# Attention blocks laid out by position: gathered corner keys and a 576-column score group

## The diff under test

The rows are laid out by position: the meta tokens are the first 16 rows of the sequence and no block of their own, so that a core's query blocks begin 16 rows into a key block, and their last 16 queries reach into the first 32 keys of the next block. Those keys, for the four query blocks of a set, are gathered side by side in one extra tile of 128 keys (KXM, KXF), and their values in another (VXM, VXF). One matmul of 64 columns (4 x 16 queries) covers them. The block of its own that held the meta tokens falls away from each set. The three groups near the diagonal, of 1024 columns each, become two of 1024 and one of 576 (256 + 256 + 64), and the 576-column group is put second in the set (third where M is 0). ScalarE's exponential reads only the columns of the group. GpSimd copies the gathered keys and makes three selects for the 576-column group; the SyncE queue gathers the values. For branch 2, eight rows of KXF and QXF mark which gathered block is later than the query's, by a score of minus infinity; the query's own cumulative gate takes one row. The angles of the owned rows are computed by themselves, and the sums of gates are transposed in 4 steps less.

```diff
...
+HEADS_OF_BLOCKS = -1
...
-    K_TOK[_c] = [(128 * _b, 512), (128 * _b + 512, 512)]
+    K_TOK[_c] = [(128 * _b, 512), (128 * _b + 512, 512 if _c < 3 else 416)]
     V_BLK[_c] = [(_b, 4), (_b + 4, 4)]
-CUM_STEPS = 17
+CUM_STEPS = 13
...
 def score_groups(M):
 
-    full = [(b, 512, 0, False) for b in range(8 * M)]
-    p = [(1 + 2 * (4 * M + mm), 2 + 2 * (4 * M + mm)) for mm in range(4)]
-    groups = [[(b, 512 * j, 512, 0, False) for j, (b, _, _, _) in enumerate(full[k:k + 2])] for k in range(0, 8 * M, 2)]
-    groups.append([(p[0][0], 0, 512, 0, False), (p[0][1], 512, 512, 0, True)])
-    groups.append([(8 * M, 0, 512, 0, False), (p[1][0], 512, 384, 128, False), (p[3][0], 896, 128, 384, False)])
-    groups.append([(p[1][1], 0, 384, 128, True), (p[3][1], 384, 128, 384, True),
-                   (p[2][0], 512, 256, 256, False), (p[2][1], 768, 256, 256, True)])
+    groups = [[(b, 0, 512, 0, False), (b + 1, 512, 512, 0, False)] for b in range(0, 8 * M, 2)]
+    d = 8 * M
+    groups.append([(d, 0, 512, 0, False), (d + 1, 512, 512, 0, True)])
+    groups.append([(d + 2, 0, 384, 128, False), (d + 6, 384, 128, 384, False), (d + 3, 512, 384, 128, True), (d + 7, 896, 128, 384, True)])
+    narrow = [(d + 4, 0, 256, 256, False), (d + 5, 256, 256, 256, True), (HEADS_OF_BLOCKS, 512, 64, 0, True)]
+    groups.insert(1 if M else 2, narrow)
     return groups
+
+
+def group_cols(G):
+    return max(c0 + n for blk, c0, n, off, diag in G.blocks)
...
     def urhs(c, M):
-        return uT[:, c, 128:T].rearrange("p (m two t) -> p m two t", two=2, t=128)[:, 4 * M:4 * M + 4, 1, :]
+        return uT[:, c, 16:16 + 2 * NOWN].rearrange("p (m two t) -> p m two t", two=2, t=128)[:, 4 * M:4 * M + 4, 1, :]
...
+    def block_heads(tile, M):
+        first = (8 * M + 2) * 128 - 224
+        return tile[:, first:first + 1024].rearrange("p (m t) -> p m t", t=256)[:, :, 224:256]
+
+    def row_tails(tile, M):
+        return tile[:, M * 512:(M + 1) * 512].rearrange("p (m t) -> p m t", t=128)[:, :, 112:128]
...
-                c0 = 0 if own(blk) else 256
+                if own(blk):
+                    for c in range(8):
+                        te.matmul(PJX[b][:, 0:256], lhsT=uT[:, c, blk * 128 - 112:blk * 128 + 16], rhs=WL[:, c, 0:256], start=(c == 0), stop=(c == 7))
                 for c in range(8):
-                    t = te.matmul(PJX[b][:, c0:432], lhsT=uT[:, c, blk * 128:(blk + 1) * 128], rhs=WL[:, c, c0:432], start=(c == 0), stop=(c == 7))
+                    t = te.matmul(PJX[b][:, 256:432], lhsT=uT[:, c, blk * 128:(blk + 1) * 128], rhs=WL[:, c, 256:432], start=(c == 0), stop=(c == 7))
                 t.then_inc(*pe_done.up(("lat", blk)))
...
+        rows, rows_x = (128, 128) if G.mla else (68, 72)
...
         for blk, c0, n, off, diag in G.blocks:
-            for p, u in made[G.mla, G.pair, "k", key_class(blk)]:
+            bank, at = c0 // 512, c0 % 512
+            for p, u in made[G.mla, G.pair, "k", G.M if blk == HEADS_OF_BLOCKS else key_class(blk)]:
                 qt.wait_ge(*copied(p, u))
-            bank, at = c0 // 512, c0 % 512
+            if blk == HEADS_OF_BLOCKS:
+                qt.wait_ge(pool_done, ("kx", G.mla, G.pair, G.M))
+                t = te.matmul(ST[s][:, bank, at:at + n].rearrange("p (m t) -> p m t", t=16), lhsT=(KXM if G.mla else KXF)[G.head][0:rows_x, G.M * 128:(G.M + 1) * 128],
+                              rhs=row_tails(query_tile(G), G.M)[0:rows_x],
+                              start=True, stop=True)
...
         for j, (blk, c0, n, off, diag) in enumerate(G.blocks):
+            if blk == HEADS_OF_BLOCKS:
+                for p, u in made[G.mla, G.pair, "v", G.M]:
+                    qt.wait_ge(*copied(p, u))
+                qt.wait_ge(vx_in[G.mla, G.M], (G.pair, "all"))
+                t = te.matmul(row_tails(OP[G.slot_o], 0), lhsT=(VXM if G.mla else VXF)[:, G.M, G.head * 64:G.head * 64 + 128],
+                              rhs=PT[G.n % 4][:, c0:c0 + n].rearrange("p (m t) -> p m t", t=16),
+                              start=False, stop=(G.last and j == last))
+                continue
...
-                ae.activation(out=PT[it.n % 4], in_=ST[it.n % 2][:, :, :].rearrange("p a b -> p (a b)"), func=AF.Exp,
+                ae.activation(out=PT[it.n % 4][:, 0:group_cols(it)], in_=ST[it.n % 2][:, :, :].rearrange("p a b -> p (a b)")[:, 0:group_cols(it)], func=AF.Exp,
                               scale=float(MLA_SCALE if it.mla else FOX_SCALE)).then_inc(*exp_done.up(it.n))
...
-
-        halves = (CST[:, :, 0:16], CST[:, :, 16:32])
+    def vector_angles(step, own_rows):
+
+        ang, kt, out, pos, n = (ANGQ, KTQ, CS4, posq_t, 16) if own_rows else (ANG, KT, CST, pos_t, NB)
+        name = "angleq" if own_rows else "angle"
...
-            vector_angles(step)
+            vector_angles(step, False)
+        for step in range(14):
+            vector_angles(step, True)
...
             b0, nb = p.i
+            if p.pair:
+                qv.wait_ge(vx_in[p.mla, p.c], (p.pair - 1, "all"))
+            pv = out.rearrange("p (b k v) -> p b k v", b=4, v=64)
+            if b0 + nb == NB:
+                nb -= 1
+                heads = (VXM if p.mla else VXF)[96:128, 3, :].rearrange("p (k v) -> p k v", v=64)
+                if not p.pair:
+                    qv.wait_ge(pool_done, "vxones_m" if p.mla else "vxones_f")
+                vector_copy(heads[:, 0:3:2, :], pv[0:32, nb, :, :], ("vx", u))
             tile = (VM if p.mla else VF)[:, b0:b0 + nb, :].rearrange("p b (k v) -> p b k v", v=64)
...
+
+    def pool_block_heads(p):
+        if pool_last:
+            qg.wait_ge(pool_done, pool_last[-1])
+        qg.wait_ge(*copied(p, p.uses[0][0]))
+        for h in range(2):
+            out = (KXM if p.mla else KXF)[h][0:64, p.c * 128:(p.c + 1) * 128].rearrange("p (m j) -> p m j", j=32)
+            ge.tensor_copy(out=out, in_=block_heads(key_tile(p.mla, h), p.c)[0:64]).then_inc(*pool_done.up(("kx" if h else "kx0", p.mla, p.pair, p.c)))
+
+    def pool_later_blocks(hi):
+
+        kx = KXF[hi][64:72, :].rearrange("p (m a j) -> p m a j", a=4, j=32)
+        qx = QXF[hi][64:72, :].rearrange("p (m a t) -> p m a t", a=4, t=128)
+        qg.wait_ge(pool_done, pool_last[-1])
+        ge.memset(kx, 1.0).then_inc(*pool_done.up(("kxones", hi)))
+        qg.wait_ge(pool_done, ("kxones", hi))
+        ge.affine_select(out=kx, in_=kx, pattern=[[0, 4], [-1, 4], [0, 32]], compare_op=ALU.is_equal, fill=0.0, base=-4,
+                         channel_multiplier=1).then_inc(*pool_done.up(("kxrows", hi)))
+        qg.wait_ge(pool_done, ("kxrows", hi))
+        ge.memset(qx, MINUS_INF).then_inc(*pool_done.up(("qxinf", hi)))
+        qg.wait_ge(pool_done, ("qxinf", hi))
+        ge.affine_select(out=qx, in_=qx, pattern=[[0, 4], [-1, 4], [0, 128]], compare_op=ALU.is_ge, fill=0.0, base=-5,
+                         channel_multiplier=1).then_inc(*pool_done.up(("qxrows", hi)))
+        qg.wait_ge(pool_done, ("qxrows", hi))
+        ge.memset(QXF[hi][64:68, :], 1.0).then_inc(*pool_done.up(("qones", hi)))
+        pool_last.append(("qones", hi))
...
+            if i - 3 in early and early[i - 3].kind == "k" and early[i - 3].i == K_TOK[early[i - 3].c][-1]:
+                pool_block_heads(early[i - 3])
...
-        at = [c0 for blk, c0, n, off, diag in G.blocks if diag]
+        at = [c0 for blk, c0, n, off, diag in G.blocks if diag and blk != HEADS_OF_BLOCKS]
         if len(at) == 1:
             p = PT[G.n % 4][:, at[0]:at[0] + 128].unsqueeze(1)
         else:
-            p = PT[G.n % 4].rearrange("p (a b) -> p a b", b=128)[:, 0:7:3, :]
+            p = PT[G.n % 4].rearrange("p (a b) -> p a b", b=128)[:, 4:8:3, :]
         qg.wait_ge(exp_done, G.n)
         if pool_last:
             qg.wait_ge(pool_done, pool_last[-1])
+        if group_cols(G) == 576:
+            heads = PT[G.n % 4][:, 512:576].rearrange("p (m r) -> p m r", r=16)
+            ge.affine_select(out=heads, in_=heads, pattern=[[32, 4], [1, 16]], compare_op=ALU.is_ge, fill=0.0, base=0,
+                             channel_multiplier=-1).then_inc(*pool_done.up(("mask0", G.n)))
+            ge.affine_select(out=p, in_=p, pattern=[[0, len(at)], [1, 128]], compare_op=ALU.is_ge, fill=0.0, base=16,
+                             channel_multiplier=-1).then_inc(*pool_done.up(("mask1", G.n)))
+            qg.wait_ge(pool_done, ("mask0", G.n))
+            ge.affine_select(out=heads, in_=heads, pattern=[[-32, 4], [0, 16]], compare_op=ALU.is_ge, fill=0.0, base=0,
+                             channel_multiplier=1).then_inc(*pool_done.up(("mask", G.n)))
+        else:
+            ge.affine_select(out=p, in_=p, pattern=[[0, len(at)], [1, 128]], compare_op=ALU.is_ge, fill=0.0, base=16,
+                             channel_multiplier=-1).then_inc(*pool_done.up(("mask", G.n)))
         pool_last.append(("mask", G.n))
-        ge.affine_select(out=p, in_=p, pattern=[[0, len(at)], [1, 128]], compare_op=ALU.is_ge, fill=0.0, base=0,
```

(116 more changed lines are left out.)

64 lines of the change are left out of this document (33 added, 31 removed).

## The computation

```python
u = rmsnorm(h, pre_norm_g)                  # h = 16 meta tokens + 4096 tokens, 1024 wide
cq, ckv, k_pe, z_mla, fq, fk, fv, f_logit, z_fox, gate_a, gate_b = split(u @ w_in)
# branch 1 (MLA, 16 heads): q from rmsnorm(cq), k and v from rmsnorm(ckv), rotary part of 32
o_mla = causal_attention(q_m, k_m, v_mla, 1/sqrt(96))
y_mla = (o_mla * silu(z_mla)) @ w_br_mla
# branch 2 (forgetting attention, 16 heads of 64): logits + cum[t] - cum[s]
cum   = cumsum(log_sigmoid(f_logit + b))
o_fox = causal_attention(fq, fk, fv, 1/8, cum)
y_fox = (o_fox * silu(z_fox)) @ w_br_fox
mixed = (sigmoid(gate_a) * y_mla + sigmoid(gate_b) * y_fox) @ w_out
out   = h + rmsnorm(mixed, post_norm_g)     # without the meta tokens
```

## Where the time went without the edit

| | us |
|---|---|
| median of 3 executions (1993.3 to 2081.8) | 1994.46 |
| the profiled execution | 1992.83 |
| span of its slowest core (cores: 1985.0 to 1991.8) | 1991.8 |
| TensorE matmul busy (share of span) | 1853.5 (93%) |
| ScalarE busy | 1338.0 (67%) |
| VectorE busy | 920.4 (46%) |
| GpSimd busy | 463.8 (23%) |
| TensorE busy from 800 to 1100 us, 300 us | 294.87 |
| TensorE busy from 100 to 200 us, 100 us (the preamble) | 66.07 |

### One profiled run, no edit

One profiled execution on the slowest core, in us unless ns is written; L12 is line 12 of the kernel. 1 busy time (PEld: TensorE's weight loads), 2 busy tenths in 40 slices (PEclk: granted clock), 3 DMA queues, 4 the chain that ended last, 5 costly groups with the idle time before them and its releaser, 6 DMA issues.

```text
span 1991.8 us, 34429 instructions; the slowest of 8 cores (1985.0 to 1991.8 us)
## 1 busy us (share of the span) xinstructions
PE 1853.5 (93%) x11239; PEld 948.9 (48%) x11239; DVE 920.4 (46%) x1523; ACT 1338.0 (67%) x1569; POOL 463.8 (23%) x735
## 2 busy tenths in 40 slices
PE   2666999999999999999999999999999999999998
PEld 1443555454445544554554455445454544444443
DVE  4565435544544464446344634454454433221227
ACT  3785667777877787778778867787788777511123
POOL 4675102211211121122111111211121112102432
PEclk9897999999999999999999999999999999999999
DMA  5642001000110010001101000100010022066318
GB/s 148 166 125 39 25 4 28 19 8 7 27 18 6 6 27 18 6 12 22 18 6 27 9 15 9 27 16 9 6 30 8 6 62 66 7 137 111 49 28 289
DMA packets 47085, 82.07 MB, mean 41 GB/s; under 512 B 10816, under 2 KB 24640, under 8 KB 46720
## 3 DMA queue, kind: packets, MB, share of 16 engines
q1 hardware_dynamic: 32016, 56.43, 9.2%
q0 software_dynamic: 14896, 23.43, 7.7%
HBM read 85.17 MB, written 18.11 MB: 52 GB/s over the span
## 4 chain that ended last, share of the span: by engine, by line
PE 79%; DVE 7%; issue 4%; ACT 3%; DMA 3%; POOL 2%; SPq 0%; DVEq 0%; ACTq 0%; POOLq 0%
PE ST L637 21%; PE OP L654 21%; PE PJ L591 6%; PE PJ L586 5%; PE PJ L566 5%; PE PJ L595 3%; DVE REGM L845 3%; PE OP L699 2%; PE ST L701 2%; PE PJ L701 2%; PE ST L699 2%; PE PJ L507 2%; PE PJ L580 1%; ACT PTR L812 1%; PE ST L716 1%
## 5 line engine op out<-in xcount | busy, mean ns | idle before, releaser
L812 ACT ACTIVATE PTR<-ST 128x1024 bf16<-128x1024 f32 x1152 | 1148.2, 1023 | 371.3 <-PE ST L637 351.8
L845 DVE CAST REGF<-PJ 64x512 bf16<-64x512 f32 (+2 forms) x280 | 183.0, 654 | 402.3 <-PE PJ L586 173.5
L654 PE MATMUL OP<-PTR,REGF 128*128 128x512 bf16 (+3 forms) x1344 | 343.2, 348 | 20.1 <-POOL PTR L1225 10.1
L637 PE MATMUL ST<-REGM 128*128 128x512 bf16 (+3 forms) x1344 | 346.1, 351 | 5.8 <-ACT PTR L812 4.6
L637 PE MATMUL ST<-REGF 68*128 68x512 bf16 (+3 forms) x1344 | 343.6, 348 | 4.2 <-ACT PTR L812 2.6
L654 PE MATMUL OP<-PTR,REGM 128*128 128x512 bf16 (+3 forms) x1344 | 344.9, 350 | 0.4 <-DVE SM L990 0.3
L1225 POOL TENSOR_SCALAR_AFFINE_SELECT PTR<-PTR 128x128 bf16<-128x128 bf16 (+1 forms) x256 | 104.1, 407 | 721.8 <-ACT PTR L812 717.4
L654 PEld LDWEIGHTS OP<-PTR,REGF 128*128 128x128 bf16 x1344 | 123.5, 97 | 149.6 <-issue 29.6
L654 PEld LDWEIGHTS OP<-PTR,REGM 128*128 128x128 bf16 x1344 | 126.0, 98 | 125.9 <-issue 5.5
L637 PEld LDWEIGHTS ST<-REGF 68*128 68x128 bf16 x1344 | 115.9, 97 | 129.4 <-issue 43.9
L845 DVE CAST REGM<-PJ 64x512 bf16<-64x512 f32 (+3 forms) x253 | 162.7, 653 | 30.0 <-PE PJ L580 16.8
(11 more groups left out here) (168 smaller groups left out, 1626.4 us busy)
## 6 DMA issues: line engine op xcount, KB each, us to landing
REGF<-xl SPq DMA_DIRECT2D x33, 512.0 KB, 3.9
WT<-w_grp POOLq DMA_DIRECT2D x56, 256.0 KB, 5.3
og_rows<-SM SPq DMA_DIRECT2D x64, 128.0 KB, 1.7
REGM<-xl SPq DMA_DIRECT2D x16, 512.0 KB, 5.7
out<-REGF SPq DMA_DIRECT2D x22, 256.0 KB, 3.5
REGM<-og_rows SPq DMA_DIRECT2D x8, 512.0 KB, 9.0
REGF<-og_rows SPq DMA_DIRECT2D x8, 512.0 KB, 16.9
out<-SM SPq DMA_DIRECT2D x10, 256.0 KB, 3.2
```

The costliest lines, as they stand in the source:

```text
L637: t = te.matmul(ST[s][:, bank, at:at + n], lhsT=key_block(G, blk)[0:rows, :], rhs=query_tile(G)[0:rows, G.M * 512 + off:(G.M + 1) * 512], ...
L654: t = te.matmul(OP[G.slot_o][:, off:512], lhsT=value_block(G, blk), rhs=PT[G.n % 4][:, c0:c0 + n], start=(G.first and j == 0), stop=(G.las ...
L812: ae.activation(out=PT[it.n % 4], in_=ST[it.n % 2][:, :, :].rearrange("p a b -> p (a b)"), func=AF.Exp, scale=float(MLA_SCALE if it.mla el ...
L845: ve.tensor_copy(out=out, in_=in_).then_inc(*dve_done.up(*event))
```

## Measured

The kernel now needs 1.7% more time.

The changed kernel takes 2032.91 us in the median against 1995.04 us before, measured side by side: ratio 1.0169, 95% interval [1.0139, 1.0199]. It is 1.7% slower, where it was forecast at 1956 us.

The account below looks back on a forecast made before the run. TensorE was taken to bound the kernel from about 250 to 1650 us. The terms, 48 - 7 + 4 - 3 - 5 - 2 = 35 us less, gave about 1958 us (1951 if loads hide); forecast 1956 us, range 1944 to 1972.

Parts of the forecast that it names:

- The saving: Score and value matmuls next to the diagonal: 3072 to 2624 columns per set, 114,688 columns in all, worth 48 us.
- a narrower projection and fewer transpositions: Forgetting branch's last key projection 96 columns narrower and four transposition steps gone: together 4 us saved.
- The charge for the 64-column matmuls: On TensorE, each charged about 0.056 us for a full weight load instead of 0.027; 256 of them return 7 us.
- its other case: On TensorE, the weight loads of the 64-column matmuls hide; the kernel then takes 1951 us.
- the hiding of GpSimd's work: Narrow group's three selects and block-head copy on GpSimd: values three groups late hide the selects; 3 us added.
- The clock: TensorE's granted clock, read as 1.0 from about 250 to 1650 us; no term for a change.
- The marking: One-time marking of later blocks' rows, first unit: about 11 us of GpSimd, of which 5 us may reach TensorE.
- The start: Fourteen more angle operations, some 6 us, delay the first normalised block; 1 to 2 us remain, 2 in the sum.
- The way to slower that was named: GpSimd's selects and copies late for narrow group's values: 0.4 us in 128 sets, 51 us, about 2009 us; no separate chance.

## Afterwards

### Why the prediction was wrong

The main cause: in second place the narrow group's selects stand in GpSimd's queue behind work that waits for VectorE, so the probabilities come late, and TensorE, which sets the end, loses time twice, by waiting and by the clock. From 270 to 1650 us it waited 35.2 us for the last of the three selects, against 9.4 us for all selects before the change, and its mean granted clock was 0.98 instead of 1.00. With the narrow group one place later, third in its set, and the one-time marking of rows in pieces, the same work took 1949.66 us (ratio to before 0.9757 [0.9733, 0.978]), against 2032.54 us for the changed kernel on the same chip. The place is most of that: with the marking in pieces and the group still second the kernel took 2007.13 us (ratio 1.0059 [1.0036, 1.0081]).

**The saving was right in size.** The prediction took 114,688 columns off TensorE for 48 us. With the group third and the marking in pieces, attention from the first score to the last value matmul took 1519.0 us against 1567.8 us before the change: 48.8 us less. That is a net figure: the 4 us forecast for a narrower projection and fewer transpositions are in it, and the new waits are taken off.

**The charge for the 64-column matmuls was too high.** It was 7 us, a full weight load behind each. In the changed kernel's timeline the next matmul starts 0.03 to 0.04 us after a 64-column one (739.92 to 739.95, 547.51 to 547.55 us), where 64 columns alone are 0.027 by the forecast; its other case, in which these loads hide, is nearly the true one. That its 1951 us lies next to the 1949.66 us measured with the group third and the marking in pieces is in part luck: that sum still charged 5 us for the marking.

**The step that failed is the hiding of GpSimd's work.** The prediction had the selects hidden because the values come three groups later, and charged 3 us. The waits for them grew by 25.8 us (35.2 against 9.4), and the clock that fell behind them cost, by estimate, about as much again. The prediction compared the durations of the selects with that distance and looked at the 9.4 us of waits before the change. Both readings are right and neither is the question: the selects are due three groups after their scores, but they start when GpSimd's queue comes to them. Where one of the shortest sets (M = 0, three groups) stands before, the product of an earlier set is ahead of them, and it waits for VectorE's normalisation: at 548.62 us a product of 1.15 us after 1.47 us of waiting, then three selects in 0.8 us, then a value matmul 0.97 us late. 28 of the 41 waits are in the sets of M = 3, which follow these. Nor did 23% of GpSimd's time in use say anything about this; at 29% it still has most of its time free, and is late.

Position and length were tried apart. With the narrow group last, where the product isn't ahead, the waits for its selects fell from 35.2 to 6.3 us and the clock rose to 1.00 without a single select less. With the group third, the waits in the sets of M = 3 fell from 28.7 to 2.2 us, while those in the sets of M = 0, where its place is the same in both kernels, did not fall (6.3 and 8.8 us). With two of the three selects left out (the gathered corner keys unmasked) and the place kept, the waits fell only to 17.4 us and the time to 1997.5 us. So the place decides more than the chain's length, though a shorter chain alone takes away half of the waits. That the product itself is what the selects queue behind is read from the traces; a kernel with the product on another engine was not tried.

**The clock was left out of the sum.** The prediction read 1.0 before the change and kept it. In the changed kernel each stretch of half clock between 370 and 1550 us begins within or just behind a group of waits: in one of them 0.65 and 0.63 us, the fall, and 0.97 us more, all within 4 us, then two 512-column matmuls at 1.06 us instead of 0.59 us. A mean of 0.98 over 1380 us is, as an estimate, some 28 us of work at full clock (rounding alone leaves 7 us either way), as much as the waits themselves. The Trainium skill, page "TensorE: Matmul & The Clock Gate", section "What's actually happening", says that TensorE's clock is gated between 1.2 and 2.4 GHz by how busy the engine has lately been. The trace agrees: two matmuls take 1.06 us or 0.59 us, and with the group third, where 10.9 us of the waits are left, the clock is 1.00 for the same matmuls.

**The marking was undersized.** Forecast: 11 us of GpSimd, 5 us of it on TensorE. The six operations of 2048 elements took 11.2 us, as forecast; four of 512 elements (2.5 us) and the time between operations were left out. In all it held GpSimd 14.8 us, the value matmul behind it waited 6.27 us, and half clock followed. Given out in pieces it made attention 9.2 us shorter (1578.1 against 1587.3 us).

**The start** came 2.9 us later at the first score matmul (170.1 against 167.2 us), forecast 1 to 2 us; in other runs of the new layout it was between 166.6 and 174.4 us, so this is no firm cost.

**The way to slower that was named** was the true one in kind: GpSimd late for the narrow group's values. It had 0.4 us in each of 128 sets, 51 us, and 2009 us. In fact it is 41 waits of up to 1.5 us, most of them in the sets behind a set of three groups, and the clock adds about as much again. It got no chance of its own, and its 2009 us lies outside the range that was given (1944 to 1972).

Against the best place, the changed kernel's attention is 68.3 us longer (1587.3 against 1519.0). Of that 24 us are waits for the selects (35.2 less 10.9), 9 us the marking, up to 28 us the clock (estimate); some 7 us are not assigned. The profiled spans of the two differ by 64.1 us (2013.2 and 1949.1), the medians by 83 us; what makes the rest is not in the profiled executions and stays open.

### What to carry to other kernels

Work that goes to an engine with much idle time is free only if it starts in time: look at what stands ahead of it in that engine's queue and what this waits for, not at busy shares and not at its own duration. The place of a short piece in the order is a size like any other: here second, third and last gave 2007.13, 1949.66 and 1979.82 us for the same work, with the marking in pieces each time. When the bounding engine gets new waits of even half a microsecond, count them twice if its clock may fall behind them.

### What the runs showed of the hardware

- The clock fell without any long wait. Between 738 and 744 us TensorE had single waits of 0.20, 0.65, 0.63 and 1.20 us, 2.68 us in all, with matmuls between them, and ran at half clock behind them (granted clock 0.50 from 743.8 to 747.2 us). Before the change single waits of up to 1.8 us left the clock at 1.00 from 270 to 1650 us.
- GpSimd's time goes by the elements per partition: a fill of 8 partitions by 2048 took 1.80 us, one of 4 by 2048 also 1.80 us, one of 8 by 512 took 0.52 us. Half the partitions saved nothing.
- A matmul of 64 gathered columns (four runs of 16) costs 0.03 to 0.04 us in the stream with its own weight load, less than the 0.056 us at which 128-column matmuls follow each other (22 in 1.23 us before the change).
